# Two transformer blocks on one core: another order of TensorE's work in the first mixer

## The diff under test

The 12 rotations are issued behind the products of the last four of the `QKB` bands and the first head's queries. The dilated values of the second and third column block are computed one pair of residues per pair of heads, at its end. Each head keeps its scores in three PSUM banks of its own and transposes into them again; projections of the next pair are spread over the steps. The 16 gate products are taken out of the gated sum, cut in three parts and issued between the steps of the dilated units, with their results kept in SBUF; the gated sum does only the up-projections. The mask of the units is loaded at the end of the heads, and the weight chunks are packed in the new order.

```diff
@@ on_pe, after the products of band b
+                    if b >= 8:
+                        turn_qkb(2 * (b - 8))
                 freed[n] = qkb_mm(2 * j + 1)
-            for c in (1, 2):
-                n, slot = take()
-                for r in range(4):
...
-                    project_vb(c, r, slot, (4 * c + r) % 8)
-                freed[n] = vb_mm(c, 3)
-            pe.wait_ge(*angle("tables"))
-            for b in range(12):
...
+        def turn_qkb(b0):
+            if b0 == 0:
+                pe.wait_ge(*angle("tables"))
+                pe.wait_ge(*isc_relu(len(INDEXED) - 1))
+            for b in (b0, b0 + 1):
+                pe.wait_ge(*qkb_copy(b))
+                if b >= 2:
                     pe.wait_ge(*rot_b(("qkb", b - 2)))
                 rotated(("qkb", b), b % 2, ROT64, QKB[:, b])
@@ heads
+        ORDER = (0, 2, 1, 3)
+        def scores_of(f, i):
+            bank, at = ((0, 3 * P), (1, 0), (0, 0), (2, 0))[i]
+            return PS[:, 3 * f + bank, at:at + (i + 1) * P]
...
+            def values_b(p):
+                c, r = 1 + p // 2, p % 2 * 2
+                if r == 0:
+                    chunks["values"] = take()
+                n, slot = chunks["values"]
+                for f in range(2):
+                    if p < NP - 1:
+                        pe.wait_ge(*rot_b(("q", p + 1, f)))
+                    else:
+                        pe.wait_ge(*vb_copy(c, f))
+                    project_vb(c, r + f, slot, 6 + f)
+                if r:
+                    freed[n] = vb_mm(c, 3)
...
+            for f in range(2):
+                project_q(0, f)
+                turn_qkb(8 + 2 * f)
+            project_k(0)
+            project_v(0)
+            turn_q(0)
             for p in range(NP):
+                more = p < NP - 1
                 weigh(p)
-                if p < NP - 1:
-                    project(p + 1)
-                add_up(p)
+                if more:
+                    for f in range(2):
+                        project_q(p + 1, f)
+                turned(p, 0)
+                if more:
+                    project_k(p + 1)
+                values(p, 0)
+                turned(p, 1)
+                if more:
+                    project_v(p + 1)
+                values(p, 1)
+                if more:
+                    turn_q(p + 1)
+                values_b(p)
@@ heads_on_act, at the end of a pair
+                if more:
+                    feed()
+                for f in range(2):
+                    copy_vb(1 + p // 2, p % 2 * 2 + f, 6 + f)
+                if p % 2:
+                    feed()
+                if p == NP - 1:
+                    c = CONST_AT["near0"]
+                    act.dma_start(MASKB[:, :, :], ...)
@@ units_on_pe
+        PARTS = [3] * 14 + [2, 2, 1, 1]
+            def gate_part():
+                g, part = divmod(state["part"], 3)
+                state["part"] += 1
+                if g % 2 == 0 and part == 0:
+                    state["n"], state["slot"] = take()
+                n, slot = state["n"], state["slot"]
+                if g >= 2 and part == 0:
+                    pe.wait_ge(*g_copy(g - 2))
...
+                for q in range(*((0, 3), (3, 6), (6, 8))[part]):
+                    at = q * 2 * P + g % 2 * P
+                    m = three(PS[:, 5 + g % 2], slot, slice(at, at + P), A[q], q == 0, q == DB - 1)
...
             def scores(n):
-                if n >= 2:
-                    pe.wait_ge(*b_low(n - 2, 1))
-                elif n == 0:
+                if n:
+                    pe.wait_ge(*b_low(n - 1, 1))
+                else:
                     pe.wait_ge(*oa_lo(NP - 1))
...
             for n in range(NU + 2):
+                gate_part()
                 if n < NU:
                     scores(n)
+                if PARTS[n] > 1:
+                    gate_part()
                 if 0 < n <= NU:
                     turned(n - 1)
+                if PARTS[n] > 2:
+                    gate_part()
                 if n > 1:
                     values(n - 2)
@@ gated sum: up-projections only, sigmoids on the kept gates
-        gated_sum(0, [(OAH[:, k], OAL[:, k]) for k in range(4)], [(OBH[:, k], OBL[:, k]) for k in range(2)],
-                  SG, TZ, ZH, ZL, lambda f, i: 0.0)
+        sum_on_pe()
+        sum_on_act()
+        sum_on_dve()
```

More of the change, by code:

```diff
@@ L792, in mixer1 @@
         PICK = sb("PICK", [P, 6, P], F32, R + 67)
-        COS16, SIN16, COS32, SIN32 = (sb(n, [P, S], F32, R + 70 + 2 * j)
-                                      for j, n in enumerate(("COS16", "SIN16", "COS32", "SIN32")))
+        COS16, SIN16, COS32, SIN32 = (sb(n, [P, S], F32, R + at) for n, at in (
+            ("COS16", 70), ("SIN16", 72), ("COS32", 115), ("SIN32", 117)))
         QI, KI = sb("QI", [P, 2, S], F32, R + 78), sb("KI", [P, S], F32, R + 82)
@@ L1099, in on_dve @@
                     .then_inc(*sel.up(i))
+            dve.wait_ge(*rot_out("kr"))
+            for f in range(2):
+                m = dve.tensor_copy(KF[NOPE:D_QK, f], KRT[NOPE:D_QK, :])
+            m.then_inc(*kr_set.up())
             for b in range(12):
@@ L1114, in mixer1, with bank_of, project_q, project_k @@
         NP = H_A // 2
-        kr_set = signal("kr_set")
+        MASKB = sb("MASKB", [P, 9, P], F32, R + 15.5)
+        in_maskb = signal("in_maskb")
         oa_mm, oa_hi, oa_lo = out_mm, out_hi, out_lo
-        SCORE_BANKS, TURN_BANKS = ((0, 1, 2, 3), (6, 7, 4, 5)), ((6, 7, 4, 5), (1, 2, 3, 6))
         AT = [0, P, 3 * P, 6 * P]
-        def heads_on_pe():
[L1121 to L1130, removed]
-                else:
[L1132 to L1135, removed]
+        ORDER = (0, 2, 1, 3)
+        def scores_of(f, i):
+            bank, at = ((0, 3 * P), (1, 0), (0, 0), (2, 0))[i]
+            return PS[:, 3 * f + bank, at:at + (i + 1) * P]
+        def bank_of(i):
+            return i or 2
+        def heads_on_pe():
+            chunks = {}
+            def project_q(p, f):
+                if f == 0:
+                    chunks["heads"] = take()
+                n, slot = chunks["heads"]
+                if p >= 2:
+                    pe.wait_ge(*vb_copy(1 + (p - 2) // 2, p % 2 * 2 + f))
+                elif p:
+                    pe.wait_ge(*rot_b(("q", 0, f)))
+                elif f == 0:
+                    pe.wait_ge(*qkb_copy(10))
+                else:
+                    pe.wait_ge(*qkb_copy(11))
+                linear(PS[0:D_QK, 6 + f], slot, f * D_QK, 2 * D_QK, CQ, width=D_QK).then_inc(*q_mm.up(p, f))
+            def project_k(p):
+                n, slot = chunks["heads"]
+                pe.wait_ge(*q_copy(p, 0))
+                linear(PS[:, 6], slot, 576, P, CK).then_inc(*k_mm.up(p))
+            def project_v(p):
+                n, slot = chunks["heads"]
+                pe.wait_ge(*q_copy(p, 1))
                 for t in range(TT):
@@ L1165, in add_up @@
[L1165 to L1186, removed]
@@ L1188, in heads_on_pe @@
-            project(0)
+                    if p == 0 and f == 0:
+                        pe.wait_ge(*rot_b(("qkb", 11)))
+                    elif p == 0:
+                        pe.wait_ge(*qkb_copy(9))
+                    elif f == 0:
+                        pe.wait_ge(*oa_lo(p - 1))
+                    for i in ORDER:
+                        n = (i + 1) * P
+                        pe.matmul(scores_of(f, i), QF[0:D_QK, f, i * P:(i + 1) * P], KF[0:D_QK, f, 0:n],
+                                  start=True, stop=True).then_inc(*at_mm.up(p, f, i))
@@ new lines, in turned, with values @@
+            def turned(p, f):
+                for i in ORDER:
+                    pe.wait_ge(*at_p(p, f, bank_of(i)))
+                    for j in range(i + 1):
+                        m = pe.transpose(scores_of(f, i)[:, j * P:(j + 1) * P],
+                                         SM[:, f, AT[i] + j * P:AT[i] + (j + 1) * P], IDENT[:, :])
+                    m.then_inc(*turn_mm.up(p, f, i))
+            def values(p, f):
+                pe.wait_ge(*pt_copy(p, f, ORDER[-1]))
+                pe.wait_ge(*v_copy(p))
+                for j in range(TT):
+                    m = pe.matmul(PS[f * NOPE:(f + 1) * NOPE, 0, j * P:S], VP[p % 2][:, j, f * NOPE:(f + 1) * NOPE],
+                                  PT[:, j, j * P:S], start=j == 0, stop=j == TT - 1)
+                m.then_inc(*oa_mm.up(p, f))
@@ L1215, in project @@
                     act.wait_ge(*oa_mm(p - 2, 1))
-                act.activation(VP[p % 2][:, :, :], PS[:, 3].rearrange("p (t c) -> p t c", c=P), ACT.Copy) \
+                act.activation(VP[p % 2][:, :, :], PS[:, 7].rearrange("p (t c) -> p t c", c=P), ACT.Copy) \
                     .then_inc(*v_copy.up(p))
[L1218 to L1239, removed]
+            def weigh(p, f):
+                for i in ORDER:
+                    sm, st = SM[:, f, AT[i]:AT[i] + (i + 1) * P], STAT[:, 32 * f:32 * f + 32]
+                    act.wait_ge(*at_low(p, f, i))
```

(195 more changed lines are left out.)

78 lines of the change are left out of this document (33 added, 45 removed).

## What the kernel has to compute

```python
def hybrid_mixer(u, pos, ...):
    proj = u @ w_in
    c_q, c_kv, k_rope, k_idx, w_idx, qkv_b, gates = jnp.split(proj, splits, axis=-1)
    ...
    o_a = dsa_branch(c_q, c_kv, k_rope, k_idx, w_idx, pos, w_uq, w_uk, w_uv, w_iq)
    o_b = dilated_branch(qkv_b.reshape(B, S, 3, N_GROUPS_B, H_B, D_HEAD_B), pos)
    g_a, g_b = jnp.split(gates, 2, axis=-1)
    z = jax.nn.sigmoid(g_a) * (o_a @ w_up_a) + jax.nn.sigmoid(g_b) * (o_b @ w_up_b)
    return z @ w_o
# dsa_branch: 8 heads (96 wide) over the 128 keys that an index score selects for each query (top_k)
# dilated_branch: rope on q and k, 3 groups (dilation 1, 4, 16) x 4 heads of 64, softmax over all groups
```

## The kernel as it stood

| | |
|---|---|
| median of 3 runs | 3232.71 us (3229.76 to 3235.28) |
| profiled execution | 3233.09 us, span 3231.4 us |
| TensorE matmuls (PE) | 3050.5 us, 94% of the span |
| weight loads (PEld) | 2451.0 us, 76% |
| VectorE (DVE), ScalarE (ACT), GpSimd (POOL) | 1122.9, 1047.2, 1275.3 us |
| gates, first 76 us of them (954 to 1030) | PE 75.91 us busy, granted clock 1.00 |

### Its profile

One profiled execution on the slowest core, in us unless ns is written; L12 is line 12 of the kernel. 1 busy time (PEld: TensorE's weight loads), 2 busy tenths in 40 slices (PEclk: granted clock), 3 DMA queues, 4 the chain that ended last, 5 costly groups with the idle time before them and its releaser, 6 DMA issues.

```text
span 3231.4 us, 32832 instructions
## 1 busy us (share of the span) xinstructions
PE 3050.5 (94%) x13526; PEld 2451.0 (76%) x13526; DVE 1122.9 (35%) x1951; ACT 1047.2 (32%) x1358; POOL 1275.3 (39%) x956
## 2 busy tenths in 40 slices
PE   7999988988899999998999988999999999989998
PEld 5888856765688778886788867787877867768886
DVE  6354035734322221103322036666661141142201
ACT  3222133214323332223322134454442243332322
POOL 2454423322007534454444433344325434444443
PEclk9999998889789999999999989999999999999999
DMA  6554211111004322221222221121212222212222
GB/s 250 196 189 187 93 62 61 66 40 39 21 14 143 104 78 92 99 97 65 99 98 92 104 73 68 66 79 66 79 53 92 92 91 92 92 66 97 99 92 91
DMA packets 42566, 296.75 MB, mean 92 GB/s; under 512 B 4657, under 2 KB 6961, under 8 KB 9522
## 3 DMA queue, kind: packets, MB, share of 16 engines
q1 hardware_dynamic: 37184, 263.47, 22.9%
q10 hardware_dynamic: 5234, 31.20, 2.5%
HBM read 292.55 MB, written 2.10 MB: 91 GB/s over the span
## 4 chain that ended last, share of the span: by engine, by line
PE 86%; DVE 7%; ACT 3%; issue 2%; DMA 1%; POOL 1%; ACTq 0%; SPq 0%; DVEq 0%
PE PS L208 23%; PE PS L210 23%; PE PS L209 23%; PE PS L1495 2%; PE PS L1349 1%; DVE TR L355 1%; PE PS L1320 1%; ACT WHI L181 1%; PE PS L1184 1%; PE PS L452 1%; PE PS L1512 1%; POOL WLO L194 1%; PE PS L2079 1%; DVE X L360 1%; PE PS L854 1%
## 5 line engine op out<-in xcount | busy, mean ns | idle before, releaser
L194 POOL TENSOR_TENSOR WLO<-RAW,WHI 128x512 fp32r<-128x512 f32 x952 | 1275.1, 1371 | 1929.3 <-ACT WHI L181 1929.2
L208 PE MATMUL PS<-AHI,WHI 128*128 128x512 f32 x2328 | 934.4, 401 | 47.2 <-DVE ALO L364 18.5
L209 PE MATMUL PS<-ALO,WHI 128*128 128x512 f32 x2328 | 914.9, 393 | 0.0
L210 PE MATMUL PS<-AHI,WLO 128*128 128x512 f32 x2328 | 914.8, 393 | 0.0
L181 ACT ACTIVATE WHI<-RAW 128x2048 fp32r<-128x2048 f32 x238 | 454.9, 1912 | 533.0 <-DMA RAW<-in_weights 509.4
L208 PEld LDWEIGHTS PS<-AHI,WHI 128*128 128x128 f32 x2328 | 442.9, 190 | 151.4 <-issue 42.2
L209 PEld LDWEIGHTS PS<-ALO,WHI 128*128 128x128 f32 x2328 | 443.3, 190 | 95.4 <-issue 5.8
L210 PEld LDWEIGHTS PS<-AHI,WLO 128*128 128x128 f32 x2328 | 442.2, 190 | 94.9
L208 PE MATMUL PS<-HHI,WHI 128*128 128x512 f32 x704 | 274.0, 389 | 0.3 <-DVE MOD L460 0.3
L210 PE MATMUL PS<-HHI,WLO 128*128 128x512 f32 x704 | 273.9, 389 | 0.0
L209 PE MATMUL PS<-HLO,WHI 128*128 128x512 f32 x704 | 273.9, 389 | 0.0
(11 more groups left out here) (376 smaller groups left out, 3707.1 us busy)
## 6 DMA issues: line engine op xcount, KB each, us to landing
RAW<-in_weights SPq DMA_DIRECT2D x238, 1024.0 KB, 4.8
MW<-in_w_mod ACTq DMA_DIRECT2D x10, 2560.0 KB, 9.9
MWF<-in_w_mod SPq DMA_DIRECT2D x8, 1024.0 KB, 15.3
MW<-in_w_mod SPq DMA_DIRECT2D x1, 2560.0 KB, 29.1
X<-in_xT SPq DMA_DIRECT2D x1, 2048.0 KB, 14.3
out_xT<-X ACTq DMA_DIRECT2D x8, 256.0 KB, 2.0
MEMT<-in_memT ACTq DMA_DIRECT2D x1, 1024.0 KB, 5.2
MASKB<-in_consts ACTq DMA_DIRECT2D x1, 576.0 KB, 3.8
```

Of the source, the lines that this page charges most:

```text
L194: m = pool.tensor_tensor(WLO[:, n % SLOTS, cols], RAW[:, n % SLOTS, cols], WHI[:, n % SLOTS, cols].bitcast(F32), ALU.subtract)
L208: pe.matmul(out, WHI[:, slot, cols], hi, start=first, stop=False)
L209: pe.matmul(out, WHI[:, slot, cols], lo, start=False, stop=False)
L210: return pe.matmul(out, WLO[:, slot, cols], hi, start=False, stop=last)
```

## On the chip

New time over old: 0.9886, so faster.

The changed kernel takes 3197.94 us (median of 4 runs, 3194.86 to 3198.93) against 3233.72 us of the kernel before on the same chip: ratio 0.9886, 95% interval 0.9874 to 0.9898, about 36 us less. The spans of the profiled executions differ by 38.0 us (3231.4 and 3193.4). Later runs of other kernels differ by up to 6 us in the part ahead of the change, so stages are compared by their own lengths. Each later kernel was timed beside the kernel before again (3236.81 or 3234.06 us there), so ratios, not times, compare them. One execution of 7342.22 us, of the kernel with split scores, was a disturbed one and is left out of its median.

A forecast was written before the change was run, and what follows sets the result against it. The prediction took TensorE, busy 94% of the span, to bound the kernel. Its terms, 14 (rotations) + 12 (heads) + 4 (mask) + 16 (dilated units) = 46 us, gave 3187 us, between 3155 and 3213.

The forecast's parts named there:

- Rotations: Before the heads: rotations that ran alone for 27 us get hidden behind the query and key products, worth 14 us.
- Heads: Four pairs of heads: dilated values between the steps fill part of at most 34 us of loss, worth 12 us.
- Units and mask: Dilated units: gate products between partly hold the clock up, 16 us; mask load moved forward at the hand-over, 4 us.
- the ceiling of 30 us: Dilated units: at full clock 102 x 0.74 = 75 us would do instead of 105, so about 30 us at most.
- The slower case that I named: Units: narrow matmuls halve the gate and value products' clock, TensorE waits for the single score buffer; about 3245 us, slower 0.06.

## Looking back

### Why the prediction was right, and where its terms were not

**The main cause.** The gain of 36 us (ratio 0.9886) was won in front of and in the heads: 15.9 us ahead of them, where the rotations no longer run alone, and 17.5 us in the four pairs. About half of these 33.4 us is TensorE's idle time (10.5 us fell to 4.1 in front of the heads, 22.3 to 12.3 in them); the rest is work that ran at a lower mean clock before. With the rotations put back behind all products the kernel took 3210.16 us in place of 3197.94. The part that looked largest, the gates between the dilated units, is worth little or nothing net: with the gate products in one block behind the units the kernel took 3195.99 us.

**Rotations: right.** The forecast was 14 us, from 27 us at a clock of 0.70 with 12.7 us of work in them, and from the selection being over at 633.1 us. The first rotation starts at 633.49 us, and TensorE is busy in all of the 22 us to 652 and in 15.9 of the next 20. Undoing this part alone gave back 12 us.

**Heads: right in direction, too small, and for half of a wrong reason.** I took 12 us and gave them to the dilated values between the steps. The trace shows 17.5. With the values in a block ahead of the heads and the new order and banks kept, the pairs took 98.4 us in place of 111.9: of these 13.5 us a gate part in front of the first unit, where TensorE had waited, gives 1.4, and the order and the three banks per head 12.1. I had read the loss of a pair as a total, busy time and clock, and not by its waits. The largest one, 9.0 us of transposes waiting for VectorE's rotations in shared banks, had a cause that no filler was needed for. But without filler the scores then wait 8.8 us for VectorE's rotated queries, and that is what the values cover: with them between the steps this wait is 1.7 us. They add only 4.0 us net, because the wait for the second values chunk, which the forecast named but did not price, cost 8.2 us: with that chunk taken in later the third pair fell from 41.8 to 33.6 us and the kernel to 3185.47 us.

**Units and mask: wrong.** 16 us for the clock and 4 for the mask were forecast; units, gates and sum gained 5.8 together. The failed step is the ceiling of 30 us, got as 102 us busy times the mean clock of 0.74, and the half that I took of it.
- Not every step scales with the clock. A unit took 6.83 us before, 3.11 of it in the scores. With the gate products in one block behind the units, some units ran wholly at half clock, in 7.34 us, and four took 5.37 us at full clock; the scores took 3.11 us in either. So full clock is worth 6.83 - 5.37 = 1.46 us in a unit and 23 us in 16, not 30. Between gate products it is less: such a unit takes 11.15 us at full clock, and its product alone is 24 matmuls at 0.228 us, 5.47 us, so the f32 steps take 5.68 there: 1.15 us saved in a unit, 18 in 16.
- The clock was held only in part. In most of the row every second unit falls to half clock right behind its scores, and now gate products stand there, which ran at full clock by themselves. Such a unit takes 12.72 us, 0.42 more than unit and product did apart (6.83 + 5.47).
- In all, units and gates take 190.7 us in place of 109.4 + 87.5 = 196.9. Of these 6.2 us 3.1 are idle time of before: 1.7 while the second unit's transposes waited for the masked scores, and 1.4 in front of the first gate product. So the mixing itself gained 3.1 us of the 16, and the mask at most 1.7 of its 4: TensorE had been busy 4.3 of the 5 us that I counted. The gated sum behind them takes 0.4 us more.
- The slower case that I named, narrow matmuls that pull down the clock in the products too, was thus half true; what was to be the rival ate most of the term. Its other half, TensorE waiting for the single score buffer, did not happen: it is busy in all of the 190.7 us. With the scores split by a gate part the clock stayed at 1.00 through 190 us, and the stretch from the units to the output projection fell to 217.8 us from 223.5.

**The sum.** 46 us were forecast and 36 measured (38 between the traces). The time lies within the range because the heads' surplus of 5.5 us and the rotations' 2 (15.9 against 14) stand against a shortfall of 14 in the units and the mask; that these misses cancel in part is luck.

### What to carry to other kernels

Before work for TensorE is placed between other steps, look at whether TensorE idles there (waits) or is busy at a lower clock. Here filling paid where there were waits: hiding the rotations, with 8.8 idle us of 27, gave 12 us, more than the idle time, since the low clock of that stretch went too. In the units, where TensorE was busy all the time, much of the low clock only moved onto the filler. A busy time times its mean clock is no estimate of the time at full clock before it is known which steps get faster with the clock: here the scores did not. Before filling a gap between steps, look at which wait ends it: here another order of the steps with banks of their own gave 12.1 of 17.5 us without any filler. When weight chunks are taken in by an engine that also has the softmax in its queue, a chunk whose slot has just been freed belongs some steps later: here that was worth 8.2 us.

### What the runs showed of the hardware

The clock granted to TensorE fell to 0.50 with TensorE 1.00 us busy in every microsecond around it: behind the 3.1 us of narrow f32 scores (L1405 and L1408 after) in every second unit, and no longer when a gate part split those scores. Behind the same scores in the other units it did not fall, and with the gates in one block it stood at 1.00 for 13 us of nothing but units, so why it falls where it does stays open. Half clock does not cost all steps alike: with the gates in one block a unit took 7.34 us wholly at half clock and 5.37 at full, its scores (64 rows by 128 columns) 3.11 us in either. The two levels seen in the windows of 1 us are 0.50 and 1.00, that is 1.2 and 2.4 GHz, and values in between are windows in which it changes. The Trainium skill ("TensorE: Matmul & The Clock Gate", section "What's actually happening") gives the gate only these two states, and the trace agrees. Its section "Why this matters for your kernels" gives idle gaps between bursts of matmuls as what lowers the rate; in the units here it fell without one, so stretches in which TensorE is busy with narrow matmuls have to be watched as well.
